# Expert rows of 32 sample tokens: fetched by slot, dotted and summed on VectorE in the V tiles

### What is the reference?

```python
def peer(h, w_pq, sub_keys, expert_u, expert_v):
    ...
    eidx = eidx.reshape(N, E)          # E = 128 experts of a token
    g = g.reshape(N, E)                # their softmax weights
    ...
        a = jax.nn.gelu(jnp.einsum('td,ted->te', xt, expert_u[et]), approximate=False)
        return jnp.einsum('te,ted->td', gt * a, expert_v[et])
```

### Which lines change?

A fetch now brings one slot column for all 32 sample tokens in four groups: partition 32 j + t holds the row of token t for slot u of group j. So the slot numbers are used as they stand, without a transpose for the sample tokens. VectorE dots 128 rows with one fixed tile `h_wide` (the 32 rows of h, four times), and the weighted sum of the V rows is a multiply and add on VectorE into `y_acc`. The fetches of U rows, too, are now behind the U loop: the dots run in V tiles 4 to 58, the sums in V tiles 63 to 117, one per 1.75 tiles. The four groups are added by eight products with `fold4` (128 x 32, four identities stacked) ahead of V tile 125. The one-hot weights, their products on TensorE and the two transposes of their result are gone.

```diff
-    rows_in = take("rows_in", [P, 4, D])
+    rows_in = take("rows_in", [P, 2, D])
+    cur[0] += 2 * D
...
-    DOT_AT = tuple(G_AT + 1 + 2 * u for u in range(NS))
-    DIAG_AT = NU + 7
-    X1_AT = NU + 20
+    X1_AT = 20
...
-    ROW_AT = tuple(NU + 9 + 15 * (u // 2) // 2 for u in range(NS))
+    SUM_FIRST = 7 * NS // 4 + 7
+    DOT_AT = tuple(4 + 7 * u // 4 for u in range(NS))
+    SUM_AT = tuple(SUM_FIRST + 7 * u // 4 for u in range(NS))
...
-            def load_h(u):
-
-                if u == 0:
-                    sp.wait_ge(S["eidx_ready"], 1)
-                if u >= 2:
-                    sp.wait_ge(S["dots_done"], u - 1)
-                sp.dma_start(rows_in[:, 2 + u % 2, :], h_save[u:u + 1, :].to_broadcast([P, D])
-                             ).then_inc(h_wide_in[u % 2], 16)
...
             for v in range(NU):
                 load_v(v)
+                if v == RING:
+                    for j in range(4):
+                        sp.dma_start(h_wide[NS * j:NS * (j + 1), :], h_save).then_inc(S["h_wide_in"], 16)
...
-            for t in range(3):
+            for t in range(2):
                 pe.wait_ge(S["slots_ready"], t + 1)
...
-            def expert_rows(u):
-
-                if u == 0:
-                    pe.wait_ge(S["diag_a_ready"], 1)
-                pe.wait_ge(row_in[u % 2], 16 * (NS // 2 + u // 2 + 1))
-                for j in range(4):
-                    mm = pe.matmul(psum[32 * j:32 * j + 32, 2, 0:2 * P], a_diag[:, u, :],
-                                   rows_in[:, u % 2, j * 2 * P:(j + 1) * 2 * P], start=(u == 0), stop=(u == NS - 1),
-                                   tile_position=(0, 32 * j), skip_group_check=True)
-                mm.then_inc(S["rows_done"], 1)
+            def sample_sums():
+
+                pe.wait_ge(S["rows_summed"], NS)
+                for c in range(KC):
+                    mm = pe.matmul(psum[:, 3, c * NS:(c + 1) * NS], y_acc[:, c * P:(c + 1) * P], fold4[:, :], start=True,
+                                   stop=True, skip_group_check=True)
+                mm.then_inc(S["sums_folded"], 1)
...
                 if v == NU - 3:
-                    pe.wait_ge(S["rows_copied"], 3)
-                    for a in range(2):
-                        mm = tr(psum[:, 3, a * P:(a + 1) * P], y_rows[:, a, :])
-                    mm.then_inc(S["rows_turned"], 1)
+                    sample_sums()
...
                 if u < 2:
-                    pool.wait_ge(S["dots_done"], NS)
+                    pool.wait_ge(S["dots_done"], NS - 1 + u)
                 else:
-                    pool.wait_ge(S["rows_done"], u - u % 2)
+                    pool.wait_ge(S["rows_summed"], u - 1)
...
             for n in range(G_AT, LO_FROM):
                 low_w(n % RING, n)
-                if n + 1 in DOT_AT:
-                    fetch_u(DOT_AT.index(n + 1))
+            for u in range(NS):
+                fetch_u(u)
...
             def dot(u):
 
-                dve.wait_ge(S["w_lo_ready"], DOT_AT[u] + 3 if u < NS - 1 else LO_FROM)
                 dve.wait_ge(row_in[u % 2], 16 * (u // 2 + 1))
-                dve.wait_ge(h_wide_in[u % 2], 16 * (u // 2 + 1))
-                dve.scalar_tensor_tensor(rows_in[:, u % 2, :], rows_in[:, u % 2, :], 1.0, rows_in[:, 2 + u % 2, :],
+                if u == 0:
+                    dve.wait_ge(S["h_wide_in"], 16 * 4)
+                dve.scalar_tensor_tensor(rows_in[:, u % 2, :], rows_in[:, u % 2, :], 1.0, h_wide[:, :],
                                          ALU.mult, ALU.mult, accum_out=dots[:, u:u + 1]).then_inc(S["dots_done"], 1)
+
+            def sum_row(u):
+
+                dve.wait_ge(row_in[u % 2], 16 * (NS // 2 + u // 2 + 1))
+                if u == 0:
+                    dve.wait_ge(S["a_s_ready"], 1)
+                    settle(dve.tensor_tensor(a_s[:, :], a_s[:, :], g_s[:, :], ALU.mult))
+                    ins = dve.tensor_scalar(y_acc[:, :], rows_in[:, 0, :], a_s[:, 0:1], None, ALU.mult)
+                else:
+                    dve.wait_ge(S["rows_summed"], u)
+                    ins = dve.scalar_tensor_tensor(y_acc[:, :], rows_in[:, u % 2, :], a_s[:, u:u + 1], y_acc[:, :],
+                                                   ALU.mult, ALU.add)
+                ins.then_inc(S["rows_summed"], 1)
...
                 if v + 2 < NU:
                     low_w(NU + v + 2)
...
+                for u in range(NS):
+                    if DOT_AT[u] == v:
+                        dot(u)
+                    if SUM_AT[u] == v:
+                        sum_row(u)
```

More of the change, by code:

```diff
@@ L148, in hybrid_kernel @@
     NU = NK
-    iT = take("iT", [P, NT])
-    jT = take("jT", [P, NT])
-    wT = take("wT", [P, NT])
+    iT = take("iT", [P, SEQ])
+    jT = take("jT", [P, SEQ])
+    wT = take("wT", [P, SEQ])
     small = take("small", [P, 64])
@@ L156, in hybrid_kernel @@
     a_s = take("a_s", [P, NS])
+    g_s = take("g_s", [P, NS])
+    fold4 = take("fold4", [P, NS])
     F0 = cur[0]
@@ L291, in hybrid_kernel @@
     x_res = take("x_res", [P, KC, NT])
-    a_diag = take("a_diag", [P, NS, NS])
-    eye = take("eye", [P, NS, NS], BF16)
-    y_rows = take("y_rows", [P, 2, P])
+    h_wide = take("h_wide", [P, D])
+    y_acc = take("y_acc", [P, D])
     y_out = at("y_out", F0, [P, 2, D])
-    assert cur[0] <= H0 + 2 * KC * SEQ
+    assert cur[0] <= H0 + 2 * KC * SEQ + 2 * SEQ
     iota_ps = psum[:, 0, 0:P]
@@ L310, in hybrid_kernel @@
     w_slice_in = [ctx.enter_context(nc.semaphore(f"w_slice_in{i}")) for i in range(SLICES)]
-    h_wide_in = [ctx.enter_context(nc.semaphore(f"h_wide_in{i}")) for i in range(2)]
     row_in = [ctx.enter_context(nc.semaphore(f"row_in{i}")) for i in range(2)]
@@ L337, in hybrid_kernel @@
     LO_FROM = G_END + RING
-    DOT_AT = tuple(G_AT + 1 + 2 * u for u in range(NS))
-    DIAG_AT = NU + 7
-    X1_AT = NU + 20
+    X1_AT = 20
     Y_ORDER = ((0, 0), (0, 1), (1, 0), (1, 1))
-    ROW_AT = tuple(NU + 9 + 15 * (u // 2) // 2 for u in range(NS))
-    assert DOT_AT[-1] < G_END and ROW_AT[-1] < LAST - 5
+    SUM_FIRST = 7 * NS // 4 + 7
+    DOT_AT = tuple(4 + 7 * u // 4 for u in range(NS))
+    SUM_AT = tuple(SUM_FIRST + 7 * u // 4 for u in range(NS))
+    assert DOT_AT[-1] + 2 < SUM_AT[0] and SUM_AT[-1] < NU - 5
     assert G_AT % RING == 0 and G_END % RING == 0 and G_END <= NU - RING
@@ L496, in load_v @@
                     sp.wait_ge(S["prod_done"], NU - RING + v + 1)
-                else:
-                    sp.wait_ge(S["dots_done"], NS)
                 sp.dma_start(v_raw(v).rearrange("p c j -> p (c j)"), v_rows[v]
@@ L535, in _ @@
                 load_u(n, n % RING)
-                if n in DOT_AT:
-                    load_h(DOT_AT.index(n))
             for v in range(NU):
                 load_v(v)
+                if v == RING:
+                    for j in range(4):
+                        sp.dma_start(h_wide[NS * j:NS * (j + 1), :], h_save).then_inc(S["h_wide_in"], 16)
                 if v == 2 * V_RING:
@@ L1028, in _ @@
                     prod_u(s, RING * m + s, wide=False)
-            for t in range(3):
+            for t in range(2):
                 pe.wait_ge(S["slots_ready"], t + 1)
-                m = P if t < 2 else 2 * TK
                 for a in range(3):
-                    mm = tr(psum[0:m, SLOT_BANKS[t], a * P:(a + 1) * P],
-                            slots[:, t, a].rearrange("p h k -> p (h k)")[:, 0:m])
+                    mm = tr(psum[:, SLOT_BANKS[t], a * P:(a + 1) * P], slots[:, t, a].rearrange("p h k -> p (h k)"))
                 mm.then_inc(S["slots_psum"], 1)
@@ L1039, in _ @@
                     prod_u(s, RING * m + s, wide=False)
-            pe.wait_ge(S["slots_copied"], 3)
+            pe.wait_ge(S["slots_copied"], 2)
             for s in range(RING):
@@ L1086, in residual @@
                                   start=False, stop=False, skip_group_check=True)
-            def expert_rows(u):
-                if u == 0:
-                    pe.wait_ge(S["diag_a_ready"], 1)
-                pe.wait_ge(row_in[u % 2], 16 * (NS // 2 + u // 2 + 1))
-                for j in range(4):
-                    mm = pe.matmul(psum[32 * j:32 * j + 32, 2, 0:2 * P], a_diag[:, u, :],
-                                   rows_in[:, u % 2, j * 2 * P:(j + 1) * 2 * P], start=(u == 0), stop=(u == NS - 1),
-                                   tile_position=(0, 32 * j), skip_group_check=True)
-                mm.then_inc(S["rows_done"], 1)
+            def sample_sums():
[4 more added lines that the diff above has]
+                mm.then_inc(S["sums_folded"], 1)
             for v in range(NU):
[L1100 to L1103, removed]
+                if v == X1_AT:
                     residual()
                 if v == NU - 3:
-                    pe.wait_ge(S["rows_copied"], 3)
-                    for a in range(2):
-                        mm = tr(psum[:, 3, a * P:(a + 1) * P], y_rows[:, a, :])
-                    mm.then_inc(S["rows_turned"], 1)
+                    sample_sums()
```

(34 more changed lines are left out.)

### What did one profiled run look like?

How to read it: one execution, slowest core, us unless ns; L and a number is a source line. 1 busy time by engine, 2 the same in 40 slices (tenths; PEclk the granted TensorE clock), 3 DMA queues, 4 the chain that set the end, 5 groups by cost and what they waited for, 6 DMA issues and landing times.

```text
span 1035.4 us, 18875 instructions
## 1 busy us (share of the span) xinstructions
PE 1016.4 (98%) x6303; PEld 846.8 (82%) x6303; DVE 716.0 (69%) x1510; ACT 518.8 (50%) x1083; POOL 454.4 (44%) x329
## 2 busy tenths in 40 slices
PE   5999999999999999999999999999999999999998
PEld 2447878889999999999999988888778887778886
DVE  2559999559999628787888866764555555555553
ACT  2124231344446467777877766643444454444542
POOL 4753443245687888887878771011111111111110
PEclk9999999999999999999999999999999999999999
DMA  9434569368755578888888876676667676676662
GB/s 340 116 125 159 174 194 344 99 230 301 252 170 182 177 243 290 280 292 277 285 286 288 285 231 225 224 269 204 224 223 240 234 231 227 225 234 234 230 226 99
DMA packets 79439, 237.39 MB, mean 229 GB/s; under 512 B 11749, under 2 KB 23661, under 8 KB 78980
## 3 DMA queue, kind: packets, MB, share of 16 engines
q1 hardware_dynamic: 65052, 195.51, 56.2%
q0 software_dynamic: 13040, 40.52, 12.1%
q10 hardware_dynamic: 1280, 0.53, 0.2%
HBM read 233.56 MB, written 3.14 MB: 229 GB/s over the span
## 4 chain that ended last, share of the span: by engine, by line
PE 83%; DVE 12%; ACTq 2%; issue 1%; DMA 1%; ACT 0%; SPq 0%; DVEq 0%
PE psum L1063 33%; PE psum L993 14%; PE psum L998 12%; PE psum L997 9%; PE psum L1009 6%; DVE top L1630 4%; DVE work_s L1631 4%; PE psum L824 2%; PE psum L580 2%; PE psum L1094 2%; ACTq L366 1%; ACTq L363 1%; PE psum L945 1%; DVE work_p L1631 1%; DMA w_rest<-w_in_blocks 1%
## 5 line engine op out<-in xcount | busy, mean ns | idle before, releaser
L1526 POOL TENSOR_TENSOR w_lo<-w_raw,w_hi 128x1024 fp32r<-128x1024 f32 x116 | 286.8, 2477 | 93.7 <-ACT w_hi L1115 91.3
L1115 ACT ACTIVATE w_hi<-w_raw 128x1024 fp32r<-128x1024 f32 x214 | 227.5, 1063 | 180.1 <-PE psum L1063 96.9
L998 PE MATMUL psum<-h_split,w_lo 128*128 128x256 f32 x1024 | 287.6, 281 | 0.0
L993 PE MATMUL psum<-h_split,w_hi 128*128 128x512 f32 x640 | 232.1, 403 | 0.0
L998 PEld LDWEIGHTS psum<-h_split,w_lo 128*128 128x128 f32 x1024 | 194.5, 190 | 0.0
L1554 POOL DMA_INDIRECT rows_in<-expert_v,eidx x32 | 45.6, 1425 | 329.3 <-PE psum L1094 317.5
L1882 DVE TENSOR_TENSOR w_lo<-w_raw,w_hi 128x1024 fp32r<-128x1024 f32 x98 | 120.1, 1225 | 77.8 <-ACT w_hi L1115 77.8
L1063 PE MATMUL psum<-w_hi,ag_hi 128*128 128x512 f32 x512 | 160.1, 394 | 0.2 <-DVE ag_lo L1889 0.2
L1063 PE MATMUL psum<-w_hi,ag_lo 128*128 128x512 f32 x512 | 158.1, 390 | 0.0
L997 PE MATMUL psum<-h_split,w_hi 128*128 128x256 f32 x768 | 140.5, 285 | 1.3 <-issue 0.8
L993 PEld LDWEIGHTS psum<-h_split,w_hi 128*128 128x128 f32 x640 | 120.4, 188 | 25.6
(11 more groups left out here) (294 smaller groups left out, 1409.4 us busy)
## 6 DMA issues: line engine op xcount, KB each, us to landing
w_raw<-expert_ut SPq DMA_DIRECT2D x128, 512.0 KB, 4.8
w_raw<-expert_v SPq DMA_DIRECT2D x86, 512.0 KB, 4.0
raw_more<-expert_v SPq DMA_DIRECT2D x42, 512.0 KB, 3.6
w_slice<-w_pq_cols SPq DMA_DIRECT2D x32, 512.0 KB, 6.1
rows_in<-h_save SPq DMA_DIRECT2D x32, 512.0 KB, 4.6
w_most<-w_in_blocks SPq DMA_DIRECT2D x8, 699.0 KB, 12.0
w_slice<-w_o_half SPq DMA_DIRECT2D x8, 512.0 KB, 4.2
v_cache<-cache_v POOLq DMA_DIRECT2D x64, 64.0 KB, 3.0
```

Of the source, the lines that this page charges most:

```text
L993: pe.matmul(psum[:, 2 + s, :], w_hi[:, s, c, :], h_split[:, c].rearrange("p a t -> p (a t)"), start=(c == 0), stop=False, skip_group_check ...
L998: mm = pe.matmul(out, w_lo[:, s, c, :], h_split[:, c, 0], start=False, stop=(c == KC - 1), skip_group_check=wide)
L1115: return act.activation(out, in_, ACT.Copy)
L1526: pool.tensor_tensor(w_lo[:, s], w_raw[:, s], w_hi[:, s].bitcast(F32), ALU.subtract).then_inc(S["w_lo_ready"], 1)
```

### What were the times without the change?

| what | value |
|---|---|
| time, median of 3 runs | 1039.28 us (1037.3 to 1040.32) |
| span of the profiled execution, first to last instruction | 1035.4 us |
| TensorE (PE) busy | 1016.4 us, 98% |
| VectorE (DVE) busy | 716.0 us, 69% |
| ScalarE (ACT) busy | 518.8 us, 50% |
| GpSimd (POOL) busy | 454.4 us, 44% |
| granted TensorE clock, mean | 1.000 |
| waits of TensorE from 300 us on, in all | 1.0 us |
| chain that ended last: the V tiles' products (L1063) | 33% |
| the same chain: the sample rows' products (L1094) | 2% |
| one weight load of 128x128 in the V tiles (L1063) | 188 ns |
| DMA traffic while sample rows of U are fetched, 0.37 to 0.60 ms | 277 to 292 GB/s |
| DMA traffic in the V loop | 204 to 240 GB/s |

### Did it help?

New time over old: 0.9863, so faster.

The changed kernel takes 1024.37 us (median; 1022.77 to 1029.17) against 1039.24 us of the kernel before: 14.9 us less, ratio 0.9863, 95% interval 0.9842 to 0.9883. Its profiled execution has a span of 1021.4 us (before: 1035.4) at a mean granted clock of 0.999.

What follows compares the result with a forecast made beforehand. TensorE was taken to bound the kernel in the V loop: 21 us of products and idle issue plus 1.5 of transposes, minus 3 for new products, about 19.5 us less, giving 1020 us, between 1013 and 1033.

Steps and rivals of the forecast that it cites:

- the 32 dots that left the U loop: U loop: moving these dots out was forecast to give nothing, since VectorE is not waited for there.
- the sum: Net gain forecast: 21 us of small products and idle issue, plus 1.5 of transposes, minus 3 for new products: about 19.5 us.
- the third set of slot transposes: Forecast to go; with the two transposes of the small products' result, perhaps 1.5 us less.
- The adding product: Eight fp32 products of 32 columns, two passes each; 16 weight loads at 188 ns were estimated to add 3 us.
- that nothing late would reach TensorE: V loop: a tile leaves VectorE 1.07 us idle and ag_lo is a tile ahead, so one late operation does not reach TensorE.
- its most likely case: 1020 us: rows come just in time, 3.8 us per row against 4.76 us available; a few late landings are likely.
- The way to the slower side: V loop: if every landing takes 8.2 us, 64 rows lose 0.74 us each, 47 in all: about 1067 us; slower chance 0.11.
- The 5.1 us that the forecast used: Row landing time in the forecast's 7.6 us for two slots: issue 1.3, landing 5.1, operation 1.2.
- Its slower sum: Row time on the slower side: (8.2 + 1.6 + 1.2) / 2 = 5.5 us a row, 47 us lost over 64 rows.

### Why was the prediction right, and where it was off?

**The main cause.** The forecast was 1020 us, between 1013 and 1033; measured were 1024.37 us. TensorE set the end of the V loop (the 128 tiles of expert_v), and it was freed of 128 small products that weighted the sample rows, eight at a time for a pair of tokens. With these products put back alone the changed kernel took 1044.69 us instead of 1024.37, and its V loop 19.2 us more; with 15 of their 16 pairs taken out of the kernel before, and nothing else changed in what it computes there, the time fell from 1040.2 to 1021.48 us and the V loop by 18.4 us. A pair costs 1.26 us: 1.00 us in the chain and 0.26 us at its edges.

**Right: only the V loop counts.** The forecast gave nothing for the 32 dots that left the U loop. That loop took 436.2 us after, 436.7 before, though its DMA traffic fell from 287 to 143 GB/s and VectorE's work by 27 us.

**Right, and slightly off: the sum.** Forecast was 21 us for the products, 1.5 for transposes that go, 3 for the new product that adds the groups: 19.5 us less. Measured in the V loop: 20.2 us for the products (16 x 1.26). The two transposes of their result had put the next product only 0.13 us later than usual (1.04 us after the tile before, where 0.91 is the rule), with 0.09 us at the edge, and the third set of slot transposes cannot be made out in a U loop that took 435.7 to 438.2 us over all six traces. The adding product holds the chain for 1.70 us, with 0.09 us at its edge. That makes 20.2 + 0.2 - 1.8 = 18.6 us.

**Wrong: that nothing late would reach TensorE.** The forecast said that ag_lo (the low part of the weighted products, which VectorE makes for each V tile and TensorE needs) is made a tile ahead, so that one late operation does not reach TensorE. For the length of a dot this held: a dot made the next ag_lo 0.65 us late, and TensorE did not wait. It failed where an operation also waits for a transfer. VectorE works in the order of its program, and a dot or sum that waits, or that follows a late subtraction, holds up the ag_lo behind it. The trace of the changed kernel has three such places after the start of the V loop. At 885 and 919 us a sum waited 1.39 and 2.23 us for its row; the products of these tiles and the next came 0.41 and 1.22 us later than the pace of 2.72 us. At 693 us a weight tile that took 7.5 us to land and the dot behind its subtraction made 0.88 us. Together these are 2.5 us. The kernel before had 14 waits of ScalarE for weight tiles after 680 us, up to 3.4 us long, and none reached TensorE; there no dot or sum stood behind them in the V loop. As an estimate, without the dot's 1.2 us the stall of 0.63 us at 693 us would not have been there.

That the transfers are needed for it is shown, in one trace each, by the run with only two fetches per pass and all VectorE work kept: its V loop was 2.5 us shorter, and after the loop's start TensorE did not wait. How much is due to late rows and how much to late tiles rests on the one trace, 1.6 and 0.9 us. The forecast put the added fetches' effect on other transfers at nothing for its most likely case; they raised the mean traffic of the V loop from 233 to 293 GB/s (one slice of the page before, around 686 us, has 269, above the 240 of its table). The median landing of a weight tile (w_raw) was 4.3 us after and 3.9 before, but 4.3 as well where only the products were taken out of the kernel before, at 243 GB/s; so it does not hang on the row traffic alone. Taking 2.5 from 18.6 gives 16.1 us, which is what the V loop lost in the two traces; that it fits to the digit is partly luck, since the changed kernel's times alone lie 6.4 us apart.

**The way to the slower side** was that every row lands at the longest time seen before, 8.2 us, which would have made the rows the limit. They were not: 7 of 64 came late, by 9.5 us in all on VectorE. With dots and sums cut to 32 of the 1024 columns, at the same traffic, the fetches landed in 4.5 to 9.1 us, median 5.4. The 5.1 us that the forecast used is a median over three kinds of transfers into the tile rows_in; the rows of expert_v alone took 6.2 us in the kernel before. Its slower sum also takes 1.6 us for an issue where the other takes 1.3, the median; with 1.3 it would be 38 us instead of 47.

**The rest.** The first U product started 2.4 us later in the trace of the changed kernel. In the four other traces it started between 221.6 and 225.1 us, the latest in a kernel whose first part is that of before; so this is within the spread of executions, and the difference of the medians, 14.9 us, is taken to be the V loop's 16.1 less such spread. The Trainium skill, in TensorEngine Tiling (Array Packing), Key Properties, says that changing the tiling mode drains TensorE; the trace is in line with it, with weight loads held up for 0.35 us on the way into a group of the small products and 0.41 us on the way out.

### What carries over to other kernels?

Where one engine is busy from end to end, a small piece of its work is worth moving to an engine with idle time between its steps, and its price is read best as the lengthening of the loop's pace, edges included, not as the busy time of the instructions. Lightening stretches in which that engine does not wait is worth nothing. Before putting an operation that waits for a transfer into the order of an engine, ask what stands behind it there: the row operations were short enough for VectorE's idle time, but where a row or a weight tile came late, the subtraction that TensorE needs next came late with them.

### What did the runs show of the hardware?

After one stall the granted TensorE clock fell to half. With dots and sums cut to 32 of the 1024 columns, the weight loads stood still for 2.58 us, and TensorE was idle from 694.26 to 696.45 us; windows of 1 us (columns as in the first fence):

```profile
694.00:695.00 1.00, 0.26 (x2) 0.00 (x0) 0.37 (x1) 1.00 (x3) 0.00 (x0) 1.00 0.93 377
695.00:696.00 1.00, 0.00 (x0) 0.00 (x0) 1.00 (x4) 1.00 (x2) 0.00 (x0) 1.00 0.83 299
696.00:697.00 1.00, 0.55 (x3) 0.50 (x4) 1.00 (x2) 1.00 (x2) 0.77 (x1) 1.00 0.92 320
697.00:698.00 1.00, 1.00 (x5) 0.79 (x4) 1.00 (x5) 0.41 (x2) 0.30 (x2) 0.88 0.84 246
698.00:699.00 1.00, 1.00 (x4) 0.80 (x3) 1.00 (x1) 0.00 (x0) 0.81 (x1) 0.50 0.51 111
699.00:700.00 1.00, 1.00 (x4) 0.81 (x3) 0.13 (x1) 0.00 (x0) 0.00 (x0) 0.50 0.81 320
700.00:701.00 1.00, 1.00 (x3) 0.73 (x3) 0.11 (x1) 0.12 (x1) 0.00 (x0) 0.50 0.83 201
```

The clock is still full during the stall and falls a microsecond after work has begun again, to 0.50, that is 1.2 of 2.4 GHz; in the microsecond after the last line it is 0.91 again. The 96 products that follow this stall take 23.67 us in the chain, against 22.08 us for as many after the shorter stall of the changed kernel, where the clock stayed at 1.00: 1.6 us on top of the wait itself. The Trainium skill, in TensorE: Matmul & The Clock Gate, Part 1, lists these two levels as the states of the clock gate, the lower for an idle engine and the higher for a busy one; the levels agree.
